# A mixture-of-experts block on one core: 8 KB runs for the expert weights, and the adaLN gate and the residual moved into the accumulation

### What does this kernel compute?

```python
D_MODEL, SEQ, N_EXPERTS, TOP_K, D_FF, MOE_BLOCK = 1024, 256, 32, 4, 1024, 128

def _clamped_swiglu(hid):
    x_glu = jnp.minimum(hid[..., ::2], SWIGLU_LIMIT)
    x_lin = jnp.clip(hid[..., 1::2], -SWIGLU_LIMIT, SWIGLU_LIMIT)
    return x_glu * jax.nn.sigmoid(SWIGLU_ALPHA * x_glu) * (x_lin + 1.0)

def body(acc, blk):                       # inside _moe, for each block of rows of one expert
    rows = lax.dynamic_slice(row_tok, (blk * MOE_BLOCK,), (MOE_BLOCK,))
    wts = lax.dynamic_slice(row_p, (blk * MOE_BLOCK,), (MOE_BLOCK,))
    e = blk_expert[blk]
    hid = h_pad[rows] @ w1[e] + b1[e]     # w1[e]: 1024 x 2048
    y = _clamped_swiglu(hid) @ w2[e] + b2[e]   # w2[e]: 1024 x 1024
    return acc.at[rows].add(y * wts[:, None].astype(y.dtype)), None

# reference, after the mixer
x = x + gt1[:, None] * (m_lat @ w_out[l])
h2_lat = _modulate(_rmsnorm(x, g_ffn_norm[l]), sh2[:, None], sc2[:, None])
y_lat = _moe(h2_lat.reshape(B * S, D), *moe_args).reshape(B, S, D)
x = x + gt2[:, None] * y_lat
return _rmsnorm(x, g_final)
```

### What does the change do?

- A unit is one row of w1 for each partition, all 2048 columns, or two neighbouring rows of w2: one run of 8 KB instead of two of 4 KB. TensorE takes w1 row block by row block and fills both pairs of banks in turn, except that the last two row blocks finish the first pair before the second. The hidden columns that go with each w2 row change, and so the transposes read every fourth column instead of every second.
- VectorE multiplies each item's output by the routing weight and by the gate gt2 into a new tile, y_all; ScalarE rounds that to the high part and VectorE subtracts for the low part. The bias rows are multiplied by the gate once, ahead of the loop.
- The four accumulating banks begin with x1 (a product with the identity), where they began with a scatter product of zeros.
- After the loop ScalarE squares the banks directly and VectorE multiplies them directly by the last norm's weight; the gate, the residual sum and GpSimd's multiplication go.

The diff, without the declarations of semaphores:

```diff
@@ -114,10 +114,12 @@
     NSTREAM = len(stream)
     NRING = 3
     MOD_DVE = 5
-    UK, UN = 2, 2 * NF
-    UPP = KT // UK
+    UN = 2 * NF
     PAIRS = 2 * FF // UN
-    UPI = UPP * (PAIRS + 1)
+    UW = PAIRS * UN
+    ROW2 = UW // D
+    BLOCKS = FF // (P * ROW2)
+    UPI = KT + BLOCKS
     JH = FF // P // 2
 
 
@@ -246,7 +248,7 @@
     rankT = rt("rankT", [E, LAT_TT, P])
     probT = rt("probT", [E, LAT_TT, P])
 
-    unit = [at(f"unit{n}", 8 * n if n < 6 else 100 + 8 * (n - 6), [P, UK, UN]) for n in range(UPI)]
+    unit = [at(f"unit{n}", 8 * n if n < 6 else 100 + 8 * (n - 6), [P, UW]) for n in range(UPI)]
     hid = at("hid", 164, [P, 2, PAIRS, NF])
     xs = at("xs", 172, [P, KT, SLOTS])
     hs = at("hs", 176, [P, 2, 2 * JH, HALF_P])
@@ -260,7 +262,8 @@
     swi = at("swi", 189, [P, 2, 2, 2 * JH, HALF_P])
     sig = at("sig", 197, [P, 2, 2 * JH, HALF_P])
     g_final_b = at("g_final_b", 201, [P, D])
-    sums = at("sums", 148, [P, LAT_TT, D])
+    y_all = at("y_all", 92, [P, 2, NF])
+    gt2_rows = at("gt2_rows", 96, [P, NF])
     out_sb = at("out_sb", 100, [P, LAT_TT, D])
     fin_junk = at("fin_junk", 108, [P, LAT_TT, D])
 
@@ -330,11 +333,13 @@
 
             return eng.value_load(item_wide[0:1, bass.ds(i, 1)], min_val=0, max_val=1)
 
-        def hid_tile(slot):
+        def hid_cols(rows, slot, part):
 
 
             g, half = divmod(slot, 2)
-            return (NF // P) * (g // 2) + 2 * half + g % 2
+            pair, r = divmod(g, 2)
+            first = pair * UN + half * NF
+            return rows[:, first:first + NF].rearrange("s (m four) -> s four m", four=4)[:, 2 * r + part, :]
 
 
         chunk_used = []
@@ -441,10 +446,8 @@
             b = d_open()
             for part in range(2):
                 for slot in range(FF // P):
-                    j = hid_tile(slot)
-                    cols = b1_rows[:, j * 2 * P:(j + 1) * 2 * P].rearrange("e (m two) -> e two m", two=2)[:, part, :]
                     g = part * (FF // P) + slot
-                    ins = pe.transpose(b[:, g * E:(g + 1) * E], cols, ident[0:E, 0:E])
+                    ins = pe.transpose(b[:, g * E:(g + 1) * E], hid_cols(b1_rows, slot, part), ident[0:E, 0:E])
             ins.then_inc(d_full, 1)
             pe.wait_ge(bias_in, 5 * 16)
 
@@ -581,18 +584,18 @@
 
             na_of_late, late_done = [], []
 
-            def scatter_block(blk, first=False, last=False):
+            def scatter_block(blk, last=False):
 
 
                 for t in range(LAT_TT):
                     for half in range(2):
                         rows = slice(half * HALF_P, (half + 1) * HALF_P)
                         for part in (y_hi, y_lo):
-                            ins = pe.matmul(bank[2 * t + half][:, :], scatter[rows, blk, t, :], part[rows, blk, :], start=first and part is y_hi,
+                            ins = pe.matmul(bank[2 * t + half][:, :], scatter[rows, blk, t, :], part[rows, blk, :], start=False,
                                             stop=last and part is y_lo, skip_group_check=True)
                     if last:
                         ins.then_inc(acc_full, 1)
-                if blk == A and not first and not last:
+                if blk == A and not last:
                     ins.then_inc(scattered, 1)
 
             def token_rows(src, name):
@@ -659,8 +662,12 @@
             mark["late"] = late_done
 
 
-            pe.wait_ge(y_out[A], 1)
-            scatter_block(A, first=True)
+
+            pe.wait_ge(x1_ok, 4)
+            for t in range(LAT_TT):
+                for n in range(2):
+                    pe.matmul(bank[2 * t + n][:, :], ident[:, :], x1[:, t, n * NF:(n + 1) * NF], start=True, stop=False,
+                              skip_group_check=True)
 
             pe.wait_ge(sel_ok, 1)
             b = d_open()
@@ -711,20 +718,39 @@
             gather((1,), xs0_banks)
             pe.wait_ge(d_empty, nd[0])
 
-            def product(i, n, blocks, dst, tokens_of, uses=True):
-
-
-
-                for m in range(UPP):
-                    w = unit[n * UPP + m]
-                    pe.wait_ge(unit_landed[n * UPP + m], i * 16 + 32)
-                    for kk in range(UK):
-                        k = m * UK + kk
-                        for blk in blocks:
-                            for half in range(2):
-                                ins = pe.matmul(dst[blk][half * HALF_P:(half + 1) * HALF_P, :], tokens_of(blk, k),
-                                                w[:, kk, half * NF:(half + 1) * NF],
-                                                start=(k == 0), stop=(k == KT - 1), skip_group_check=True)
+            def both_halves(out, lhs, w, k):
+
+                for half in range(2):
+                    ins = pe.matmul(out[half * HALF_P:(half + 1) * HALF_P, :], lhs, w[:, half * NF:(half + 1) * NF],
+                                    start=(k == 0), stop=(k == KT - 1), skip_group_check=True)
+                return ins
+
+            def into_hidden(i, blocks):
+
+
+                banks = {A: bank[4:6], B: bank[6:8]}
+                late = KT - 2
+                order = [(k, n) for k in range(late) for n in range(PAIRS)] + [(k, n) for n in range(PAIRS) for k in range(late, KT)]
+                for k, n in order:
+                    if n == 0:
+                        pe.wait_ge(unit_landed[k], i * 16 + 32)
+                    for blk in blocks:
+                        if blk == B and (k, n) == (0, PAIRS - 1):
+                            pe.wait_ge(y_out[A], i + 1)
+                        ins = both_halves(banks[blk][n], xs[:, k, blk * HALF_P:(blk + 1) * HALF_P], unit[k][:, n * UN:(n + 1) * UN], k)
+                    if n == PAIRS - 1:
+                        ins.then_inc(unit_used, 1)
+                    elif k == KT - 1:
+                        ins.then_inc(pair0_full, 1)
+
+            def out_of_hidden(i, blk, dst, uses=True):
+
+                for m in range(BLOCKS):
+                    pe.wait_ge(unit_landed[KT + m], i * 16 + 32)
+                    pair, half = divmod(m, 2)
+                    for r in range(ROW2):
+                        slot = 2 * (2 * pair + r) + half
+                        ins = both_halves(dst, hs[:, blk, slot, :], unit[KT + m][:, r * D:(r + 1) * D], m * ROW2 + r)
                     if uses:
                         ins.then_inc(unit_used, 1)
                 return ins
@@ -736,8 +762,8 @@
                 dst = bank[6:8] if blk == B else bank[4:6]
                 for part in range(2):
                     for g in range(JH):
-                        pair, jj = divmod(g, 2)
-                        cols = hid[:, blk, pair, jj * 2 * P:(jj + 1) * 2 * P].rearrange("s (m two) -> s two m", two=2)[:, part, :]
+                        pair, r = divmod(g, 2)
+                        cols = hid[:, blk, pair, :].rearrange("s (m four) -> s four m", four=4)[:, 2 * r + part, :]
                         ins = pe.transpose(dst[part][:, g * P:(g + 1) * P], cols, ident[:, :])
                     ins.then_inc(ht_full[blk], 1)
 
@@ -756,11 +782,7 @@
                 pe.wait_ge(xs_out, i * 2 + 2)
                 if wide:
                     pe.wait_ge(sc_out, i + 1)
-                for n in range(PAIRS):
-                    if wide and n == 1:
-                        pe.wait_ge(y_out[A], i + 1)
-                    product(i, n, blocks, {A: bank[4 + n], B: bank[6 + n]},
-                            lambda blk, k: xs[:, k, blk * HALF_P:(blk + 1) * HALF_P])
+                into_hidden(i, blocks)
                 if wide:
                     scatter_block(A)
                     transpose_hid(i, B)
@@ -784,20 +806,18 @@
                     pe.wait_ge(sc_out, i + 1)
                     scatter_block(A)
 
-                place = {hid_tile(slot): slot for slot in range(FF // P)}
-                hs_of = lambda blk, k: hs[:, blk, place[k], :]
                 if wide:
                     pe.wait_ge(hs_ok[B], i + 1)
-                    product(i, PAIRS, [B], {B: bank[5]}, hs_of, uses=False).then_inc(yb_full, 1)
+                    out_of_hidden(i, B, bank[5], uses=False).then_inc(yb_full, 1)
                 pe.wait_ge(xs_out, i * 2 + 3)
                 pe.wait_ge(hs_ok[A], i + 1)
-                product(i, PAIRS, [A], {A: bank[7]}, hs_of)
+                out_of_hidden(i, A, bank[7])
                 if wide:
                     pe.wait_ge(y_out[B], i + 1)
                     pe.wait_ge(sc_out, i + 2)
                     scatter_block(B)
 
-            pe.wait_ge(b2_in, 16)
+            pe.wait_ge(b2_ok, 1)
             items_pe = item_count(pe)
             with pe.Fori(0, items_pe) as i:
                 wide = item_of(pe, i)
@@ -850,17 +870,16 @@
 
 
                 w1 = w_exp_in[0][bass.ds(e, 1)].rearrange("a (t p) n -> (a p) t n", p=P)
-                w2 = w_exp_out[0][bass.ds(e, 1)].rearrange("a (t p) n -> (a p) t n", p=P)
+                w2 = w_exp_out[0][bass.ds(e, 1)].rearrange("a (m p r) n -> (a p) m (r n)", p=P, r=ROW2)
```

(75 more changed lines are left out.)

### Where does the old version spend its time?

One profiled execution on the slowest core, in us unless ns is written; L12 is line 12 of the kernel. 1 busy time (PEld: TensorE's weight loads), 2 busy tenths in 40 slices (PEclk: granted clock), 3 DMA queues, 4 the chain that ended last, 5 costly groups with the idle time before them and its releaser, 6 DMA issues.

```text
span 1444.1 us, 18715 instructions
## 1 busy us (share of the span) xinstructions
PE 1370.3 (95%) x6574; PEld 649.0 (45%) x6575; DVE 445.6 (31%) x930; ACT 350.2 (24%) x614; POOL 26.7 (2%) x72
## 2 busy tenths in 40 slices
PE   5999999999998899999999999999999999999995
PEld 2477644464434444444444443433344344445442
DVE  1116699983125212121212221212112121112113
ACT  3136601013011211222222222312222222223222
POOL 3000000001000000000000000000000000000001
PEclk9999999999999999999999999999999999999998
DMA  8433314441968996987999999999999999999994
GB/s 312 179 117 117 117 59 143 149 175 40 364 258 330 346 388 243 383 315 309 421 421 421 421 421 421 421 421 421 421 421 421 421 421 373 421 421 420 421 421 195
DMA packets 138777, 465.93 MB, mean 323 GB/s; under 512 B 8977, under 2 KB 9217, under 8 KB 138592
## 3 DMA queue, kind: packets, MB, share of 16 engines
q1 hardware_dynamic: 138752, 465.60, 81.2%
HBM read 464.52 MB, written 1.05 MB: 322 GB/s over the span
## 4 chain that ended last, share of the span: by engine, by line
PE 63%; SPq 19%; DMA 8%; DVE 3%; ACT 3%; issue 2%; POOL 0%; POOLq 0%; DVEq 0%; ACTq 0%
PE bank L725 30%; PE bank L370 19%; SPq L863 17%; DMA unit<-in_w_exp_in 7%; PE bank L680 5%; PE bank L591 2%; PE bank L741 2%; PE bank L398 1%; ACT hid L1182 1%; PE bank L531 1%; SPq L845 1%; PE bank L456 1%; PE bank L558 1%; PE bank L523 0%; DMA vec_rows<-in_b_ada 0%
## 5 line engine op out<-in xcount | busy, mean ns | idle before, releaser
L725 PE MATMUL bank<-unit,xs 128*64 128x512 f32 x2176 | 482.3, 596 | 22.6 <-DMA unit<-in_w_exp_in 17.4
L725 PEld LDWEIGHTS bank<-unit,xs 128*64 128x64 f32 x2176 | 152.9, 137 | 345.4 <-issue 287.8
L725 PE MATMUL bank<-unit,hs 128*64 128x512 f32 x1088 | 240.3, 595 | 0.0
L1584 DVE TENSOR_TENSOR swi<-bank,b1T 128x512 f32<-128x512 f32 x68 | 46.7, 687 | 428.5 <-PE bank L741 428.5
L725 PEld LDWEIGHTS bank<-unit,hs 128*64 128x64 f32 x1088 | 75.3, 137 | 148.5 <-issue 138.2
L1182 ACT ACTIVATE hid<-bank 128x512 f32<-128x512 f32 x68 | 40.0, 597 | 413.3 <-PE bank L725 413.3
L370 PE MATMUL bank<-weights,hT 128*128 128x512 f32 x320 | 137.7, 592 | 0.0
L680 PE MATMUL bank<-pick,h 128*128 128x128 f32 x1024 | 121.1, 277 | 1.8 <-DVE swi L1584 1.8
L680 PEld LDWEIGHTS bank<-pick,h 128*128 128x128 f32 x1024 | 118.3, 194 | 2.5 <-issue 2.3
L1325 DVE SCALAR_TENSOR_TENSOR yT_sq<-u,wdwT,yT_sq 128x256 f32<-128x256 f32 x240 | 116.4, 485 | 8.6
L1613 DVE SCALAR_TENSOR_TENSOR y_lo<-bank,slot_prob,y_hi 128x512 fp32r<-128x512 f32 x34 | 25.5, 751 | 242.4 <-ACT y_hi L1211 223.3
(11 more groups left out here) (272 smaller groups left out, 858.0 us busy)
## 6 DMA issues: line engine op xcount, KB each, us to landing
unit<-in_w_exp_in SPq DMA_DIRECT2D x248, 1024.0 KB, 17.3
unit<-in_w_exp_out SPq DMA_DIRECT2D x124, 1024.0 KB, 16.4
weights<-in_w_in SPq DMA_DIRECT2D x14, 2048.0 KB, 7.7
weights<-in_w_ada SPq DMA_DIRECT2D x12, 2048.0 KB, 10.2
weights<-in_w_gla_out SPq DMA_DIRECT2D x2, 2048.0 KB, 7.7
weights<-in_w_conv_out SPq DMA_DIRECT2D x2, 2048.0 KB, 14.7
weights<-in_w_out SPq DMA_DIRECT2D x2, 2048.0 KB, 10.9
b_ada_b<-in_b_ada SPq DMA_DIRECT2D x1, 2048.0 KB, 12.4
```

Of the source, the lines that this page charges most:

```text
L725: ins = pe.matmul(dst[blk][half * HALF_P:(half + 1) * HALF_P, :], tokens_of(blk, k), w[:, kk, half * NF:(half + 1) * NF], start=(k == 0), ...
L1584: dve.tensor_tensor(dst, banks[part][:, :].rearrange("p (j c) -> p j c", c=HALF_P), b1, ALU.add).then_inc(ht_out[blk], 1)
```

### How long did it take before?

| | before |
|---|---|
| median of 3 timed runs | 1447.25 us (1446.67 to 1447.67) |
| the profiled execution's own time | 1445.85 us |
| its span | 1444.1 us |
| granted TensorE clock, mean | 0.991 of full speed |
| busy: TensorE, weight load, VectorE, ScalarE, GpSimd | 95%, 45%, 31%, 24%, 2% |
| read from HBM | 464.52 MB, 322 GB/s over the span |
| chain of waits, share of the span | TensorE 63%, the queue that issues DMAs 19%, DMA 8%, VectorE 3%, ScalarE 3% |
| TensorE, products of an item with w1 and with w2 | 482.3 us and 240.3 us busy |
| TensorE, gathers | 121.1 us busy |
| TensorE's idle time before products with w1, ended by a weight transfer | 17.4 us |
| weight transfers of the loop | 248 for w1 and 124 for w2, 1024 KB each |
| one pass of VectorE over 128x512, two operands | 0.69 us |

### Faster or slower?

The kernel now needs 0.6% less time.

| | before | after |
|---|---|---|
| median | 1447.47 us (6 runs, 1446.67 to 1449.78) | 1437.88 us (6 runs, 1433.54 to 1442.45) |
| ratio | | 0.994, 95% interval 0.9922 to 0.9959 |
| span of the profiled execution | 1444.1 us | 1431.7 us |
| end of the last expert product to the end of the span | 16.4 us | 11.2 us |

The change made the kernel faster by 0.6%. Its profiled execution was the fastest of its runs, so the difference between the two traces (12.3 us, unrounded) is more than the difference of the medians (9.6 us).

The account below looks back on a forecast made before the run. In the mixture of experts the weight stream was taken to bound the middle and TensorE the end. The terms -8 + 3.4 + 1.2 - 4.7 + 0.8 gave -7.3 us, so 1440 us, range 1434 to 1448 us.

Parts of the forecast that it names:

- The stream: Expert weights' transfers: 8 KB runs save about 3.4 ns fixed cost each, 426 GB/s, 0.34 us an item over about 23: -8 us.
- The start: Ahead of the first expert product: residual products delay routing, and waiting for gated bias rows adds about 2 us: together +3.4 us.
- Wide items: Expert loop: each waits about 0.8 us longer for the last output's bank, three times, half absorbed by the stream: +1.2 us.
- The end: After the last scatter product: no residual addition, squares start from the accumulators, -4.7 us; last output's extra VectorE pass, +0.8 us.
- The way to the other side: Weight stream stays at 421 GB/s, strided transposes and later buffer releases add 2 us: 1451 us; slower was given 0.09.

### Why was the prediction right, and which of its terms were off?

The kernel went from 1447.5 to 1437.9 us, ratio 0.994 (0.9922 to 0.9959); 1440 was predicted. The main cause is the expert weights' stream. With 8 KB runs it moves 428 GB/s instead of 421, and an item that it bounds takes 29.44 instead of 29.89 us. With the runs and their order alone the kernel took 1434.4 us, ratio 0.990 (0.9867 to 0.9932); with the gate and residual part alone it took 1446.2 us, ratio 0.9998 (0.9979 to 1.0018). Most of the mechanisms were foreseen, but that the sum came so near is luck: the stream and the end gave more than forecast, the start and the wide items cost more, and these misses cancelled.

**The stream, predicted -8 us.** The step said that each run has a fixed cost of 3.4 ns, taken from 412 GB/s with 2 KB runs and 421 with 4 KB, so that 8 KB runs would give 426 GB/s and 0.34 us an item over some 23 items. The mechanism was right and the size too small. In the traces before and after, the stretches that the stream bounds took 9.9 us less, and with runs and order alone the kernel was 11.5 us faster by the medians. With runs of 8, 4 and 2 KB in the same kernel an item took 29.44, 29.89 and 30.5 us, which is 4.7 ns a run, 0.45 us an item. The step's error is in a reading: the 412 GB/s came from a 10 us window of another stage whose packets were not all of 2 KB, but 1499 of 2 KB and 256 of 4 KB. At 4.7 ns a run that mix gives the measured 412 GB/s, and runs of 2 KB alone would give 409 (estimates from the figures above; 6144 runs make an item 30.8 us). Three GB/s are enough to turn 4.7 ns into 3.4. For 256-byte descriptors the Trainium skill, "DMA: Bandwidth & Descriptors", section "Why small descriptors are slow (HBM only)", names a fixed overhead for each packet of about 3 cycles. At the 850 MHz that the same page of the Trainium skill gives for the fabric this is 3.5 ns (an estimate). The runs of 2 to 8 KB here show more, 4.7 ns. The same page of the Trainium skill, section "Where 436 GB/s comes from", gives 435.2 GB/s as the ceiling of the ports. Taking 1536 runs at 4.7 ns on 16 engines (0.45 us) off the 29.44 us of an item leaves 12.58 MB in 28.99 us, 434 GB/s, so the traces agree with that ceiling, and longer runs have at most another 1.5% to give (an estimate).

**Where that time is seen.** The prediction had TensorE need 28.4 us for a narrow item; it needs 27.4. So the stream is the bound in fewer items than it said, items 13 to 21 and 29 to 30 of 31 before, and 14 (in part) to 21 and 30 (in part) after. The gain is still larger than those items times 0.45 us, since the stream keeps its lead from the last point where it had to wait for TensorE. That was the wide item 4, and again the wide item 22. From item 5 to 21 that makes 17 x 0.45 = 7.7 us, and items 13 to 21 together took 7.3 us less; from 23 to 30 it makes 3.6, and items 29 and 30 took 2.6 us less. So the cheaper runs counted in some 25 items, near the 23 of the prediction, though the stream is seen as the bound in only 11.

**The start, predicted +3.4 us.** The trace has +2.4 us to the first expert product, from the two causes named (residual products ahead of the routing's, the wait for gated bias rows). The step left out the clock. TensorE's pause before its first expert product grew from 1.5 to 3.6 us. In all five traces with the longer pause (3.57 to 3.67 us) the granted clock was at half when that product began, in stretches of 3.4 or 6.8 us; in the two with 1.5 us it was full there. In the eighth, with the weight runs alone, it had been at half for 12.6 us before that product, with a pause of only 0.77 us, so the pause isn't the only way to it. In the trace with the gate and residual part alone the first two items ran at a mean granted clock of 0.90 instead of 0.97 and took 65.1 instead of 60.4 us, of which 1.0 us is a longer pause between them. Together that was 6.6 us by the third item, more than the end gained. With the residual products and the wait for the bias rows moved out of the way the changed kernel took 1433.0 us, ratio 0.9892 (0.9868 to 0.9915). So the start cost about half a per cent, 5 to 7 us by the ratios. How much half clock a given run meets varies: ten runs of the changed kernel went from 1432.9 us at a mean clock of 0.991 to 1445.1 us at 0.982.

**Wide items, predicted +0.8 us each.** Right in size: 50.69 became 51.51 us, of which 0.6 is TensorE waiting for the last item's output. The wait needs both parts of the change: with the weight runs alone a wide item takes 50.85 us, with the gate and residual part alone 50.69. The prediction let the stream absorb half of the three items' sum (+1.2 us). The traces show +1.6 us for the first two and +0.8 for the third, so none of it was absorbed; the stream itself stops in a wide item.

**The end, predicted -4.7 + 0.8 us.** It gained 5.2 us (16.4 to 11.2), not 3.9. The last output's chain grew by 0.65 us, near the 0.8 predicted. From the last scatter product to the last scaling it took 5.8 us less, against 4.7. The missing 1.1 us fit GpSimd's share of the old end. While GpSimd multiplied a 128x1024 tile, the VectorE pass beside it took 2.41 us instead of 0.69. Timeline of the end with the weight runs alone, where the old end is kept:

```profile
1424.88 0.69 DVE L1658 TENSOR_TENSOR x<-x,sums 128x512 f32<-128x512 f32 x1
...
1425.72 2.34 POOL L1011 TENSOR_TENSOR out_sb<-x,g_final_b 128x1024 f32<-128x1024 f32 x1 [975.00 <-DVE x L1658]
...
1426.20 2.41 DVE L1658 TENSOR_TENSOR x<-x,sums 128x512 f32<-128x512 f32 x1
```

The change took that multiplication off GpSimd, and with it the slow pass, which is 1.7 us over the 0.69 us of its neighbours. The prediction doesn't name it; no run changed this alone.

**The way to the other side** was that the stream stays at 421 GB/s and the kernel ends at 1451 us. With the changed kernel's products and runs of 4 KB it took 1454.5 us, ratio to before 1.0049 (1.0026 to 1.0073). So that side was real: without the longer runs this kernel loses, and more than was forecast, as it takes 15 us more than the changed kernel. In the traces 9.9 of that is the longer runs' gain, and 5.3 is that the stream restarts later after a wide item (last transfer 9.7 us after the next item's start instead of 6.6, and 9.4 instead of 7.1). Runs of 4 KB in the old kernel's buffers restarted in 6.3 to 7.6 us, so it isn't their length alone; the pieces are interleaved in the buffers here, and whether that does it stays open. Half clock, which follows the stream's waits in three items there, cost nothing: each such item and the next took 59.76 to 59.95 us together, and two that the stream bounds take 59.78.

### What carries over to other kernels?

When a DMA stream is the bound of a stage, compare its full rate at several run lengths in the same stage, and price a fixed cost for each run; from 4 to 8 KB it was worth 1.5% of the stage here. Its gain counts from the last point where the stream had to wait, so look where it waits and not only where it bounds. Work taken from the end of a kernel isn't free if it moves into a chain that TensorE waits on: with the gate and residual part alone, the 5 us gained behind the last product were lost again by the third item, in a later first product and at half clock. With the work put into pauses that were there anyway the changed kernel became 5 to 7 us faster. And where a delay falls decides what it costs: of 6.6 us ahead of the stream's last stop 5.6 were left at the end of the stream-bound items, and of 3.3 us in the items after it nothing.

### What did the runs show of the hardware?

- A run of 2, 4 or 8 KB from HBM costs 4.7 ns beyond its bytes on one of 16 DMA engines, and nothing levels off between 4 and 8 KB (29.44, 29.89 and 30.5 us for an item of 12.58 MB). The packets' own records last 84, 159 and 309 ns: 75 ns for each 2 KB and 9 ns fixed, so about half of the fixed part doesn't show in the rate.
- The sequencer that issues transfers of 1 MB is held when 7 or 8 of them are on their way with runs of 4 KB (an issue then lasts 2.1 us instead of 0.37), and only at 10 or 11 with 8 KB.
- The last transfer of the narrow item behind a wide one landed 6.3 to 7.8 us after that item's start with runs of 4 KB in contiguous buffers and with 8 KB, and 9.1 to 9.7 us with runs of 2 or 4 KB in interleaved pieces.
- A VectorE pass over 128x512, both inputs in SBUF, took 2.41 us instead of 0.69 while GpSimd worked on 128x1024 float32 in SBUF, in both traces with the old end and GpSimd in it (before, and the weight runs alone).
- Waits of 0.54 and 1.39 us in one item were followed by half clock in three of eight items of the 4 KB trace and in none of the stream-bound items of the 8 KB traces (0.24 and 1.38 us there).
- Between the first and the second item TensorE pauses for 2.0 to 4.7 us, in two traces of the same kernel for 2.00 and 3.72, with nothing in the profile that ends the wait. Its cause is open.
